# Conv phase of a Conformer branch: all diagonal weights built first, conv and LayerNorm run chunk by chunk of tokens

### What is the reference?

```python
ua, ub = jnp.split(u, 2, axis=-1)
z = dwconv1d(ua * jax.nn.sigmoid(ub), p['conv_dw_w'], p['conv_dw_b'])   # width 31, 512 channels
z = jax.nn.silu(layernorm(z, p['conv_ln_g'], p['conv_ln_b']))           # over the 512 channels
branch_b = jnp.einsum('bte,ed->btd', z, p['w_proj_b'])
```

### What was edited?

There are now 124 diagonals, for all four `ct`, built in a loop ahead of the projections, with one key per `ct`. All projections stand next, and the convolution after them, in a loop over token chunks with the `ct` inside; the two context pieces of 256 tokens become one matmul of 512 with a two-segment operand. The LayerNorm of a chunk stands right behind the convolution of that chunk. `zT` and `zsqT` have keys per chunk and `ct`, the LayerNorm buffers are doubled, and most operations carry a modelled cost.

```diff
--- before.py
+++ after.py
@@ -607,50 +607,61 @@
     SEG0 = [15, 301, 587]
     gluT = sb("gluT", [128, 4, GP], BF16, "p1b")
     zsqT = sb("zsqT", [128, 4, TF], BF16, "p1b")
-    diag = sb("diag", [128, CW, 128], BF16, "p1b")
+    diag = sb("diag", [128, 4 * CW, 128], BF16, "p1b")
     sgt = [sb("sgt%d" % i, [128, 512], BF16, "p1b") for i in range(2)]
-    lnm = sb("lnm", [128, 512], F32, "p1b"); lnr = sb("lnr", [128, 512], F32, "p1b"); lnt = sb("lnt", [128, 512], F32, "p1b")
+    lnm = [sb("lnm%d" % i, [128, 512], F32, "p1b") for i in range(2)]; lnr = [sb("lnr%d" % i, [128, 512], F32, "p1b") for i in range(2)]
+    lnt = [sb("lnt%d" % i, [128, 512], F32, "p1b") for i in range(2)]
     S.op("pool", lambda: P.memset(gluT[:], 0.0), writes=[gluT])
-    conv_chunks = [(15, 0, 256), (301, 256, 256), (587, 512, 512), (587 + 512, 1024, 512), (587 + 1024, 1536, 128)]
+    for ct in range(4):
+        for tap_ in range(CW):
+            S.op("dve", lambda tap_=tap_: V.tensor_scalar(diag[:, ct * CW + tap_, :], ident_b[:], cp("convw", ct * CW + tap_), None, ALU.mult), reads=[ident_b, cpk], writes=[("diag", ct)], c=0.29)
     for ct in range(4):
         wa, wak = wsmall(); load_w(wa, w_in[:, OFF["ua"][0] + ct * 128:OFF["ua"][0] + (ct + 1) * 128], wak)
         wu, wuk = wsmall(); load_w(wu, w_in[:, OFF["ub"][0] + ct * 128:OFF["ub"][0] + (ct + 1) * 128], wuk)
-        for tap_ in range(CW):
-            S.op("dve", lambda tap_=tap_: V.tensor_scalar(diag[:, tap_, :], ident_b[:], cp("convw", ct * CW + tap_), None, ALU.mult), reads=[ident_b, cpk], writes=[diag])
         for ci, (c0, n) in enumerate(TCH):
             pA = psum(); pB = psum()
             proj_fm(wa, wak, c0, n, pA)
             proj_fm(wu, wuk, c0, n, pB)
             sg = sgt[ci % 2]
-            S.op("act", lambda: A.activation(sg[:, 0:n], pB[:, 0:n], AF.Sigmoid, bias=cp("bub", ct)), reads=[pB, cpk], writes=[sg])
+            S.op("act", lambda: A.activation(sg[:, 0:n], pB[:, 0:n], AF.Sigmoid, bias=cp("bub", ct)), reads=[pB, cpk], writes=[sg], c=0.6)
             pieces = [(0, 256, SEG0[0]), (256, 256, SEG0[1])] if c0 == 0 else [(0, n, SEG0[2] + c0 - 512)]
             for (o_, n_, d0) in pieces:
                 S.op("dve", lambda o_=o_, n_=n_, d0=d0: V.scalar_tensor_tensor(gluT[:, ct, d0:d0 + n_], pA[:, o_:o_ + n_], cp("bua", ct), sg[:, o_:o_ + n_], ALU.add, ALU.mult),
-                     reads=[pA, sg, cpk], writes=[gluT])
-        for (ds, c0, n) in conv_chunks:
+                     reads=[pA, sg, cpk, gluT], writes=[("gluT", ct)], c=0.7)
+    tapped = False
+    cchunks = [("P", 0, 512), ("S", 512, 512), ("S", 1024, 512), ("S", 1536, 128)]
+    for cj, (kind, c0, n) in enumerate(cchunks):
+        for ct in range(4):
             p = psum()
             for tap_ in range(CW):
-                S.op("pe", lambda tap_=tap_: T.matmul(p[:, 0:n], diag[:, tap_, :], gluT[:, ct, ds + tap_ - 15:ds + tap_ - 15 + n], start=(tap_ == 0), stop=(tap_ == CW - 1)),
-                     reads=[diag, gluT], writes=[p], skip_self=True)
-            S.op("act", lambda: A.activation(zT[:, ct, c0:c0 + n], p[:, 0:n], AF.Identity, bias=cp("convb", ct)), reads=[p, cpk], writes=[zT])
-            S.op("act", lambda: A.activation(zsqT[:, ct, c0:c0 + n], p[:, 0:n], AF.Square, bias=cp("convb", ct)), reads=[p, cpk], writes=[zsqT])
-    tap("zT", zT[:, :, :].rearrange("p k t -> p (k t)"), [128, 4 * TF], zT)
-    for (ds, c0, n) in conv_chunks:
+                if kind == "P":
+                    rhs = gluT[:, ct, 0:572].rearrange("p (s x) -> p s x", s=2)[:, :, tap_:tap_ + 256]
+                    out_ = p[:, 0:512].rearrange("p (s x) -> p s x", s=2)
+                else:
+                    ds = SEG0[2] + c0 - 512
+                    rhs = gluT[:, ct, ds + tap_ - 15:ds + tap_ - 15 + n]
+                    out_ = p[:, 0:n]
+                S.op("pe", lambda tap_=tap_, rhs=rhs, out_=out_: T.matmul(out_, diag[:, ct * CW + tap_, :], rhs, start=(tap_ == 0), stop=(tap_ == CW - 1)),
+                     reads=[("diag", ct), gluT, ("gluT", ct)], writes=[p], skip_self=True, c=n / 2300.0 + 0.05)
+            S.op("act", lambda: A.activation(zT[:, ct, c0:c0 + n], p[:, 0:n], AF.Identity, bias=cp("convb", ct)), reads=[p, cpk], writes=[("zT", cj, ct)], c=0.6)
+            S.op("act", lambda: A.activation(zsqT[:, ct, c0:c0 + n], p[:, 0:n], AF.Square, bias=cp("convb", ct)), reads=[p, cpk], writes=[("zsqT", cj, ct)], c=0.6)
+        zk = [("zT", cj, ct) for ct in range(4)]; zqk = [("zsqT", cj, ct) for ct in range(4)]
+        lm, lr, lt = lnm[cj % 2], lnr[cj % 2], lnt[cj % 2]
         pm = psum(); pq = psum()
         for ct in range(4):
-            S.op("pe", lambda ct=ct: T.matmul(pm[:, 0:n], ones_b[:], zT[:, ct, c0:c0 + n], start=(ct == 0), stop=(ct == 3)), reads=[ones_b, zT], writes=[pm], skip_self=True)
+            S.op("pe", lambda ct=ct: T.matmul(pm[:, 0:n], ones_b[:], zT[:, ct, c0:c0 + n], start=(ct == 0), stop=(ct == 3)), reads=[ones_b] + zk, writes=[pm], skip_self=True, c=n / 2300.0 + 0.05)
         for ct in range(4):
-            S.op("pe", lambda ct=ct: T.matmul(pq[:, 0:n], ones_b[:], zsqT[:, ct, c0:c0 + n], start=(ct == 0), stop=(ct == 3)), reads=[ones_b, zsqT], writes=[pq], skip_self=True)
-        S.op("act", lambda: A.mul(lnm[:, 0:n], pm[:, 0:n], 1.0 / DB), reads=[pm], writes=[lnm])
-        S.op("dve", lambda: V.tensor_tensor(lnt[:, 0:n], lnm[:, 0:n], lnm[:, 0:n], ALU.mult), reads=[lnm], writes=[lnt])
-        S.op("dve", lambda: V.scalar_tensor_tensor(lnr[:, 0:n], pq[:, 0:n], 1.0 / DB, lnt[:, 0:n], ALU.mult, ALU.subtract), reads=[pq, lnt], writes=[lnr])
-        S.op("dve", lambda: V.tensor_scalar(lnr[:, 0:n], lnr[:, 0:n], EPS, None, ALU.add), reads=[lnr], writes=[lnr])
-        S.op("act", lambda: A.activation(lnr[:, 0:n], lnr[:, 0:n], AF.Ln), reads=[lnr], writes=[lnr])
-        S.op("act", lambda: A.activation(lnr[:, 0:n], lnr[:, 0:n], AF.Exp, scale=-0.5), reads=[lnr], writes=[lnr])
+            S.op("pe", lambda ct=ct: T.matmul(pq[:, 0:n], ones_b[:], zsqT[:, ct, c0:c0 + n], start=(ct == 0), stop=(ct == 3)), reads=[ones_b] + zqk, writes=[pq], skip_self=True, c=n / 2300.0 + 0.05)
+        S.op("act", lambda: A.mul(lm[:, 0:n], pm[:, 0:n], 1.0 / DB), reads=[pm], writes=[lm], c=0.6)
+        S.op("dve", lambda: V.tensor_tensor(lt[:, 0:n], lm[:, 0:n], lm[:, 0:n], ALU.mult), reads=[lm], writes=[lt], c=1.1)
+        S.op("dve", lambda: V.scalar_tensor_tensor(lr[:, 0:n], pq[:, 0:n], 1.0 / DB, lt[:, 0:n], ALU.mult, ALU.subtract), reads=[pq, lt], writes=[lr], c=0.7)
+        S.op("dve", lambda: V.tensor_scalar(lr[:, 0:n], lr[:, 0:n], EPS, None, ALU.add), reads=[lr], writes=[lr], c=0.6)
+        S.op("act", lambda: A.activation(lr[:, 0:n], lr[:, 0:n], AF.Ln), reads=[lr], writes=[lr], c=0.6)
+        S.op("act", lambda: A.activation(lr[:, 0:n], lr[:, 0:n], AF.Exp, scale=-0.5), reads=[lr], writes=[lr], c=0.6)
         for ct in range(4):
-            S.op("dve", lambda ct=ct: V.tensor_tensor(lnt[:, 0:n], zT[:, ct, c0:c0 + n], lnm[:, 0:n], ALU.subtract), reads=[zT, lnm], writes=[lnt])
-            S.op("dve", lambda ct=ct: V.tensor_tensor(lnt[:, 0:n], lnt[:, 0:n], lnr[:, 0:n], ALU.mult), reads=[lnt, lnr], writes=[lnt])
-            S.op("act", lambda ct=ct: A.activation(zT[:, ct, c0:c0 + n], lnt[:, 0:n], AF.Silu, bias=cp("lnb", ct), scale=cp("lng", ct)), reads=[lnt, cpk], writes=[zT])
+            S.op("dve", lambda ct=ct: V.tensor_tensor(lt[:, 0:n], zT[:, ct, c0:c0 + n], lm[:, 0:n], ALU.subtract), reads=[("zT", cj, ct), lm], writes=[lt], c=0.8)
+            S.op("dve", lambda ct=ct: V.tensor_tensor(lt[:, 0:n], lt[:, 0:n], lr[:, 0:n], ALU.mult), reads=[lt, lr], writes=[lt], c=1.1)
+            S.op("act", lambda ct=ct: A.activation(zT[:, ct, c0:c0 + n], lt[:, 0:n], AF.Silu, bias=cp("lnb", ct), scale=cp("lng", ct)), reads=[lt, cpk], writes=[("zT", cj, ct), zT], c=0.7)
     tap("zact", zT[:, :, :].rearrange("p k t -> p (k t)"), [128, 4 * TF], zT)
     end_phase("p1b")
```

### What did one profiled run look like?

The page is one execution under the profiler, slowest core; times in us unless marked ns, Lnnn a source line. Parts: engine busy times, 40 slices in busy tenths (PEclk is TensorE's granted clock), DMA queues, the critical chain, the costliest instruction groups (busy, mean ns, idle before and its releaser), DMA issues.

```text
span 1615.3 us, 22090 instructions; the slowest of 8 cores (1587.8 to 1615.3 us)
## 1 busy us (share of the span) xinstructions
PE 1134.0 (70%) x6329; PEld 581.5 (36%) x6432; DVE 610.9 (38%) x1248; ACT 383.9 (24%) x719; POOL 249.2 (15%) x235
## 2 busy tenths in 40 slices
PE   1432699688761654553599995914999999993996
PEld 0121247344440323342244442412444444441442
DVE  0086245522213228886123331855323323310335
ACT  2332000011123524442122221053222222220013
POOL 1056000300000006331222100025111111001000
PEclk9655799799885785555799997955999999996998
DMA  8700400611100000000977723405343343209012
GB/s 231 165 1 1 53 1 1 63 17 14 12 3 0 1 14 20 8 1 1 121 98 82 87 20 78 144 0 53 34 40 33 34 40 33 27 1 146 10 40 117
DMA packets 123279, 74.59 MB, mean 46 GB/s; under 512 B 94872, under 2 KB 114968, under 8 KB 123160
## 3 DMA queue, kind: packets, MB, share of 16 engines
q0 software_dynamic: 114368, 45.67, 24.4%
q1 hardware_dynamic: 8792, 27.50, 4.9%
HBM read 111.47 MB, written 7.35 MB: 74 GB/s over the span
## 4 chain that ended last, share of the span: by engine, by line
PE 64%; DVE 10%; DMA 10%; issue 7%; POOL 4%; ACT 4%; DVEq 0%; SPq 0%; ACTq 0%; POOLq 0%
PE ps L546 26%; PE ps L1012 7%; PE ps L633 6%; PE ps L970 5%; PE ps L563 5%; DMA arena<-w_ada 4%; PE ps L929 3%; PE ps L905 3%; DMA arena<-w_in 3%; PE ps L459 2%; PE ps L597 2%; DVE arena L510 2%; POOL arena L511 2%; DMA arena<-w_down 2%; PE ps L515 1%
## 5 line engine op out<-in xcount | busy, mean ns | idle before, releaser
L546 PE MATMUL ps<-arena 128*128 128x512 bf16 (+2 forms) x2321 | 533.9, 350 | 53.0 <-DMA arena<-w_in 23.5
L546 PEld LDWEIGHTS ps<-arena 128*128 128x128 bf16 x2384 | 220.3, 99 | 287.9 <-issue 66.7
L1012 PE MATMUL ps<-arena 128*128 128x512 bf16 x518 | 116.5, 386 | 28.5 <-DMA arena<-w_down 28.0
L633 PE MATMUL ps<-arena 128*128 128x256 bf16 (+2 forms) x611 | 106.2, 314 | 21.8 <-DVE arena L619 20.9
L970 PE MATMUL ps<-arena 128*128 128x512 bf16 x396 | 118.8, 381 | 0.7
L977 DVE TENSOR_TENSOR arena<-arena,ps 128x512 bf16<-128x512 bf16 x66 | 45.4, 688 | 165.4 <-PE ps L546 164.9
L459 PE MATMUL ps<-arena 128*128 128x512 bf16 x187 | 63.7, 442 | 57.3 <-DMA arena<-w_ada 57.1
L515 PE MATMUL ps<-arena 128*128 128x128 bf16 x264 | 33.4, 306 | 95.0 <-DVE arena L510 92.8
L563 PE MATMUL ps<-arena 128*128 128x512 bf16 (+1 forms) x470 | 76.2, 316 | 27.2 <-DMA arena<-w_in 26.5
L953 DVE TENSOR_SCALAR arena<-arena 128x128 bf16<-128x128 bf16 x198 | 54.4, 289 | 86.9 <-PE ps L970 65.6
L1012 PEld LDWEIGHTS ps<-arena 128*128 128x128 bf16 x528 | 52.2, 99 | 92.7 <-issue 32.3
(11 more groups left out here) (151 smaller groups left out, 1357.4 us busy)
## 6 DMA issues: line engine op xcount, KB each, us to landing
arena<-xs SPq DMA_DIRECT2D x25, 512.0 KB, 20.4
arena<-w_ada POOLq DMA_DIRECT2D x12, 1024.0 KB, 9.8
arena<-w_up POOLq DMA_DIRECT2D x44, 256.0 KB, 4.3
arena<-w_in POOLq DMA_DIRECT2D x36, 256.0 KB, 5.3
arena<-w_down POOLq DMA_DIRECT2D x4, 1408.0 KB, 27.6
arena<-xp SPq DMA_DIRECT2D x8, 512.0 KB, 8.3
ys<-arena SPq DMA_DIRECT2D x8, 512.0 KB, 2.6
arena<-w_in POOLq DMA_DIRECT2D x2, 1024.0 KB, 13.7
```

What stands on the lines that cost most here:

```text
L546: S.op("pe", lambda kt=kt: T.matmul(p[:, 0:n], wtile[:, kt, :], hT[:, kt, c0:c0 + n], start=(kt == 0), stop=(kt == 7)), reads=(wkey if isi ...
L633: S.op("pe", lambda tap_=tap_: T.matmul(p[:, 0:n], diag[:, tap_, :], gluT[:, ct, ds + tap_ - 15:ds + tap_ - 15 + n], start=(tap_ == 0), st ...
L1012: S.op("pe", lambda f=f: T.matmul(p[:], actT[:, f, gi * 128:(gi + 1) * 128], wd[f // 11][:, f % 11, :], start=(f == 0), stop=(f == NF - 1) ...
```

### What were the times without the change?

| | before |
|---|---|
| time, median of 3 runs | 1612.52 us (1611.8 to 1614.21) |
| profiled execution | 1617.09 us, span of its slowest core 1615.3 us |
| TensorE matmul busy in the span | 1134.0 us (70%) |
| VectorE busy | 610.9 us (38%) |
| ScalarE busy | 383.9 us (24%) |
| conv matmuls (L633) | 106.2 us busy, 21.8 us idle before them |
| diagonals (L619) | 40.3 us busy on VectorE |
| chain that ended last | TensorE 64%, VectorE 10%, DMA 10% |

### What was expected?

TensorE was taken to bound the phase wherever fed, with some 85 of 236.4 us idle; 151 busy + 15 + 5 = 171 us in place of 236 saves 65 us, giving 1548 us, between 1532 and 1568.

### What happened to the run time?

Change in run time: -4.7%.

The changed kernel takes 1537.44 us (median of 10 runs) where the kernel before takes 1613.07 us (10 runs): ratio 0.9531, 95% interval 0.9521 to 0.9541, or 75.6 us less. The forecast was 1548 us, 1532 to 1568.

A forecast was written before the change was run, and what follows sets the result against it.

The forecast's parts named there:

- the larger of the two: Ahead of the LayerNorm sums TensorE waits 55.9 us for the last SiLU; ahead of the convolution 20.9 us for diagonals.
- the keys and buffers as the reason for the serial LayerNorm: LayerNorm sums wait for the previous chunk's last SiLU, since one key covers zT and one buffer set serves every chunk.
- the new wait behind the diagonals: First channel tile's projections: all 124 diagonals precede the first gated product; TensorE stands 8 to 22 us, say 15.
- 151 us of TensorE busy: First projection to first q projection: TensorE's busy time, 16.25 + 28.48 + 97.45 + 8.75, kept unchanged in the forecast sum.
- About 5 us were forecast for the end of the phase: Of the 55.9 us LayerNorm wait about 5 remain, for the last sums and full PSUM banks in the q projections.
- 171 us were forecast in place of 236: First projection to first q projection: 151 busy + 15 + 5 = 171 us in place of 236.
- 20 forecast: TensorE's idle time in the phase: 15 us behind the diagonals and 5 us at the end.
- 65 were forecast: Saving in the phase up to the first q projection: 65 us, with nothing behind it changed.
- the mechanism: LayerNorm of the first two chunks hides under the next chunk's convolution, half the third's under the last; diagonal waits go.

### Why was the prediction right, and where its terms were off?

**The main cause.** The LayerNorm no longer stands in the open behind the convolution. With the loop order and the dependency keys of the LayerNorm put back and all else of the change kept, the kernel took 1586.91 us, 0.9806 of the kernel before against 0.9531, and the stretch from the first projection to the scan grew from 226.2 to 267.0 us. Nearly all of those 40.8 us is waiting: with both put back TensorE stands 47.4 us for the last SiLU of the chunk before (the activation that ends a LayerNorm step), in the changed kernel 6.9 us for the last evacuations (ScalarE's copies out of PSUM), both on core 2, the slowest. That is about half of the 79.0 us by which the stretch shrank (305.2 to 226.2, median of the cores), and 0.0275 of the 0.0469 by which the ratio lies below 1. The prediction named this wait as the larger of the two that the change removes, and it was.

**Which part of the edit carries the overlap.** The loop order: with one key for all of `zT` and one set of buffers, but the chunk loop outside, the stretch was 230.3 us. With keys per chunk and the old order it was 247.8. With chunks outside, a LayerNorm step of 18.5 us (from one chunk's sums to the next in the kernel before) fits under the 27 us that the next chunk is convolved, whatever the keys allow; with channel tiles outside, TensorE gets as far as the projections of q and stands there 7.1 + 12.3 us because PSUM banks wait for ScalarE, which is still in the LayerNorm. The prediction took the keys and buffers as the reason for the serial LayerNorm; they alone bring 19.2 of the 40.8 us, the order alone 36.7.

**The other half.** Four sets of diagonals alone on the kernel before gave 16.8 us of the stretch (305.2 to 288.4; time 0.9903). The merge of the two context pieces gave 8.9 more (279.5). All projections put ahead of the convolution, a key per channel tile for the gated product and the modelled costs gave the last 12.5 together (267.0); which of the three, no run tells. On core 2 most of it is that TensorE waited 11.5 us behind the diagonals without them and 2.8 with them. These shares hold for this order of adding: in the changed kernel the merge is worth 0.8 us of the stretch, and its ratio can't be told from that without it (0.9542 and 0.9531).

**The term that was mis-sized: the new wait behind the diagonals.** The prediction saw that all 124 diagonals would go ahead of the first gated product, and they did. It priced them at 37 to 50 us and had TensorE, once its eight PSUM banks are full, stand 8 to 22 us, say 15. They took from 291.6 to 324.0 us, 32.4 us, and TensorE waited 0.8 to 6.4 us for the gated product, depending on the core, 3.0 on the slowest. Two things were off. The prices were 0.25 us, which is how long one takes, and 0.36 us, from a run of 23 in the kernel before, where every diagonal has the same key and so waits for the one ahead. With one key per channel tile the list scheduler alternates between two tiles, and 65 of them took 0.18 us each from start to start; with the four sets of diagonals alone put into the kernel before, 65 took the same 11.81 us. That the key is the reason is read from the code; no run isolates it. The Trainium skill, page "VectorE: DVE Perf Modes", section "The DRAIN you can't avoid", says that the next operation waits for the pipe to empty, that one that isn't held starts earlier, and that a semaphore after each of eight copies cost nothing extra. A distance of 0.18 us between operations of 0.25 agrees with an early start; the 0.36 us of the chain of one key are not what was measured for the copies. And on the slowest core TensorE did not stand after the 64 matmuls of the first channel tile, which fill the eight banks, but after 80.

**Busy time was taken as fixed.** The prediction kept 151 us of TensorE busy. On core 6, from which it was read, the phase was busy 150.7 us before and 141.2 us after, while the mean granted clock rose from 0.83 to 0.97. After each wait for diagonals the kernel before ran some time at the lower level of the clock, 1.2 GHz. Its stretches behind the first such wait, of 5.1 us, and then behind the second and third, of 5.0 and 10.8 us:

```profile
363.70:367.10 3.40, 3.38 (x13) 1.75 (x14) 0.00 (x0) 0.00 (x0) 0.00 (x0) 0.51 0.02 5
367.10:378.70 11.60, 11.55 (x81) 7.82 (x81) 0.00 (x0) 0.00 (x0) 0.00 (x0) 1.00 0.00 1
406.30:411.40 5.10, 5.05 (x18) 2.63 (x19) 0.00 (x0) 0.00 (x0) 0.00 (x0) 0.50 0.02 3
449.80:452.50 2.70, 2.46 (x9) 1.48 (x11) 0.00 (x0) 0.00 (x0) 0.00 (x0) 0.50 0.00 0
```

13 matmuls in 3.40 us at a clock of 0.51, then 81 of the same mix in 11.60 us at 1.00: 0.26 against 0.14 us each. By these rows the 40 matmuls at the lower level cost some 5 us more (an estimate). The LayerNorm sums are another part: they were busy 8.75 us in a tail at a clock of 0.57, and now lie within the convolution at full clock, all but the last chunk's.

**What was left over.** About 5 us were forecast for the end of the phase, for the last sums and for full PSUM banks under q. 6.9 were measured for the last sums, and 0.6 for ScalarE under q. ScalarE in the changed kernel, in order of time:

```profile
453.72 0.81 ACT L664 ACTIVATE arena<-arena 128x512 bf16<-128x512 f32 x1
454.44 0.35 ACT L646 ACTIVATE arena<-ps,arena 128x128 bf16<-128x128 f32 x1
...
456.28 0.81 ACT L664 ACTIVATE arena<-arena 128x512 bf16<-128x512 f32 x1 [0.71 <-DVE arena L663]
457.00 0.35 ACT L646 ACTIVATE arena<-ps,arena 128x128 bf16<-128x128 f32 x1
```

The convolution of the last chunk ends at about 451.1 us. Its evacuations (L646, L647) were placed behind the first and the second SiLU (L664) of the chunk before, and ScalarE keeps its order, so the last sums start at 458.0 us.

**The sum.** For the phase, from its first projection to the first of q, 171 us were forecast in place of 236. Measured are 154.0 on core 2, the slowest, and 152.5 on core 6 (301.7 to 454.2 us). Of the 18.5 us between forecast and core 6 about 10 are busy time and 9 idle time (20 forecast, 11.3 measured). So the phase saved 82 us on the slowest cores, where 65 were forecast, and the kernel 75.6. Little of the rest was lost elsewhere: on the slowest cores the part ahead of the phase takes 1.6 us more than before, q and k 0.4, and all behind the first matmul of the scan 0.9 (1006.2 and 1007.1 us). A comparison of medians of the cores says little there, since in every execution the cores lie in two groups behind the scan, near 995 and 1005 us. Some 4 us lie between a profile and a median: the execution of the kernel before that was profiled took 1617.09 us, its median 1613.07. So the mechanism was right, but the phase was 17 us off and the forecast only 10.6 from the median; that the total came nearer than its terms was luck.

### What carries over to other kernels?

Where a normalisation needs all channel tiles of a chunk, put the chunk loop outside and the tile loop inside: the order was worth 36.7 us here without any finer keys, finer keys without the order 19.2. Price an operation by a row with the same dependencies as it will have; the same VectorE operation took 0.36 us from start to start in a chain of one key and 0.18 in two. And price an edit in the kernel that it will stand in: one LayerNorm step fewer was worth 8.9 us in the open and nothing measurable under the convolution.

### What did the runs show of the hardware?

The longest diagonal took 6.09 us where the median is 0.25, in the kernel before and in the changed one. Beside it, in both, GpSimd set the gated product's buffer to zero (start us, length us; the kernel before, then the changed one):

```profile
290.77 5.95 POOL L613 MEMSET arena<- 128x7016 bf16 x1 [127.74 <-DVE arena L619]
292.04 5.94 POOL L614 MEMSET arena<- 128x7016 bf16 x1 [128.20 <-DVE arena L617]
```

One VectorE operation stood for about the length of one GpSimd operation. The Trainium skill, page "SBUF — State Buffer", section "Who interferes with whom", says that VectorE's `tensor_scalar` can use a port pair that it shares with GpSimd, and that the second one then blocks fully until the first has ended; the two lengths, 6.09 and 5.94 us, agree with that. No run here moves the GpSimd operation away, so the port is argued and not shown. And a short matmul hid its weight load: with a new diagonal for each, 85 matmuls of 128 columns took 4.95 us in the last chunk on core 6, 58 ns each, while the mean weight load of the convolution took 97 ns.
